# A two-layer hybrid trunk on one core: two modulation jobs moved into the projection, two into the merge, and activation tables called early

## The chip, the cores and the metric

The kernel runs on one core of one Trainium2 chip. The metric is device time in microseconds (us) of one execution, as the median of several. The engines are TensorE (PE), VectorE (DVE), ScalarE (ACT), GpSimd (POOL) and SyncE (SP); SP and POOL issue the transfers, and each engine runs its own instruction stream in program order, waiting on semaphores where the program says so.

## The reference

Two layers over 256 latent and 256 context tokens of width 1024; only the latent tokens are returned, so layer 1 computes the second halves of its stages for the latent tokens alone.

```python
mod = silu(c) @ w_ada[l] + b_ada[l]          # 6 * 1024 columns; the same with c_ctx for the context rows
sh1, sc1, gt1, sh2, sc2, gt2 = split(mod, 6)
h = rms(x, n1_g) * (1 + sc1) + sh1
z = h @ w_in                                  # 2944 columns: A, B and C below, and the gate g_r
o_a = gqa(rope(rms(q)), rope(rms(k)), v)      # A: 6 heads, 2 key heads
o_n = neighbourhood(q, k, v, rpb)             # B: 4 heads, learned position bias
o_r = retention(q, k, v, decay)               # C: 6 heads, both directions, chunks of 128
y = [head_norm(o_a), head_norm(o_n), head_norm(o_r) * silu(g_r)]
x = x + gt1 * (concat(y) @ w_out)
x = x + gt2 * moe(rms(x, n2_g) * (1 + sc2) + sh2)   # 16 experts, top 2
return rms(x, final_g)
```

## The kernel before

**Weights** are streamed by SP in blocks of up to 2 MB (512 columns of 1024 rows) through a ring of six slots, `sb_ring`. Block b lies in slot b % 6; `load` (L522) waits until the semaphore `w_used` shows that block b - 6 has been used, and `full(b)` is what a consumer waits for. The order of the blocks is the list `STREAM`: modulation jobs 0 to 5, six projection blocks of layer 0, modulation jobs 6 to 13, two blocks of the out projection, jobs 14 to 20, the expert blocks, then the same for layer 1 with jobs 21 to 23. While a projection runs, slot 5 holds the rounded copies of its weights (`win_hi`, `win_lo`); the number of the block that would lie there is left out, a "hole".

**A modulation job** makes 512 columns of `mod` for both conditioning rows. `ada_parts` (L609) is 8 matmuls, four of them side by side in 32 columns of the array each, into one PSUM bank. A copy on VectorE (L1521) or ScalarE (L1240 in retention, L1419 in the router) brings the four partial sums into the used-up ring slot, `ada_total` (L615) adds them with one more matmul and frees the slot, and `ada_biased` (VectorE, L1442 with 2x512) adds the bias. The rows are stored to HBM by POOL, to be read back as columns or as rows broadcast over the partitions. Jobs 0 to 3 make shift and scale of the first norm; 4 and 5 make the gate `gt1`; 6 to 11 are what the second norm and `gt2` need, 12 and up belong to layer 1. Jobs 0 to 3 (`ADA_START`) run at the start, 4 and 5 (`ADA_NORM`) right behind the transposes of the shift and scale rows, 6 to 11 (`ADA_RET`) two to each head pair of retention, 12, 13 and 21 (`ADA_MERGE`) ahead of the out projection, and the rest around the router.

**The projection** keeps float32 accuracy with three matmuls for each product: L664 (high weights, high rows), L665 (low weights) and L666 (low rows). `win_rounds` (ScalarE, L1159) rounds a chunk of 128 rows of a block, and `win_rests` (VectorE, L1442) takes the rest; there are four buffers. The rows h come in by `rows_transposed` (TensorE, L633), `cols_moved` (scale and shift, four of eight blocks on ScalarE at L1133, four on VectorE at L1494), `cols_rounded` (ScalarE, L1142) and `cols_rest` (VectorE, L1442 with 128x1024). Passes: block 0 for token tiles 0 and 1, block 0 for tiles 2 and 3 (pass 1), then blocks 1 to 5 for all four. Tiles 2 and 3 are transposed halfway through the first pass.

**Retention** goes over three pairs of heads. ScalarE makes decay factors by Exp (`decays`, L1206 to L1211) and VectorE tables from them, `scores` (L764) and `output` (L780) run on TensorE, `kept` (ScalarE, L1216) copies the output, `output_transposed` (L789) and `moved` (ScalarE, L1221) put it back into `z`. In the first pair, behind the decays, ScalarE also makes Silu of the gate columns (L1233), which needs another table of functions (`ACT_TABLE_LOAD`).

**The merge**: ScalarE squares the head outputs of a token tile (L1401), VectorE sums them by head (L1710), ScalarE takes the root (L1409), VectorE scales the row by head and by `mix_g` (`merge_row`, from L1717 on), TensorE transposes it (L633), ScalarE (L1123) and VectorE (L1516) move the halves to `T`, and TensorE multiplies by `w_out` (`out_projection`, L822). The squares are written to `T`, so the first move to `T` waits for all sums. Jobs 12 and 13 run their partial products at its head, and their totals follow.

Norms take their root at L1105 on ScalarE (Sqrt), the router's softmax its Exp at L1416, the experts their Silu at L1255; each change of function set loads a table.

Of the kernel before, what the change touches and what calls it, by code (L numbers as in the profile page):

```python
# [11 lines left out]
ALU = mybir.AluOpType  # L12
# [42 lines left out]
def pieces(places):  # L55
# [8 lines left out]
N_ADA, N_WIN, N_WOUT, N_MOE = 12, 6, 2, 3 * N_EXP  # L64

ADA_START = range(0, 4)
ADA_NORM = range(4, 6)
ADA_RET = range(6, 12)
ADA_MERGE = [range(12, 14), range(21, 22)]
# [4 lines left out]
WIN0, WOUT0, MOE0 = [0] * DEPTH, [0] * DEPTH, [0] * DEPTH  # L74
STREAM = [("ada", ADA_START), ("ada", ADA_NORM), ("win", 0), ("ada", ADA_RET), ("ada", ADA_MERGE[0]), ("wout", 0),
          ("ada", ADA_ROUTE[0]), ("ada", ADA_SLOTS[0]), ("moe", 0), ("win", 1),
          ("ada", ADA_MERGE[1]), ("wout", 1), ("ada", ADA_ROUTE[1]), ("ada", ADA_SLOTS[1]), ("moe", 1)]
_b = 0
for _kind, _what in STREAM:
    if _kind == "ada":  # L80
        for _job in _what:
            _ada_first[_job] = _b
            _b += 1
    else:
        {"win": WIN0, "wout": WOUT0, "moe": MOE0}[_kind][_what] = _b

        _b += {"win": N_WIN + 1, "wout": N_WOUT, "moe": N_MOE}[_kind]
HOLES = [w + N_WIN - 1 for w in WIN0]
assert all(h % RING == RING - 1 for h in HOLES)
# [11 lines left out]
def win_block(l, n):  # L101

    return WIN0[l] + n + (n == N_WIN - 1)
# [142 lines left out]
def trunk(nc, g, out):  # L246
# [8 lines left out]
    with ExitStack() as ctx:  # L255
# [46 lines left out]
        eps = sb("eps", [P, 1])  # L302
# [45 lines left out]
        colT_mm = sem("colT_mm")  # L348
# [46 lines left out]
        def full(b):  # L395

            skipped = sum(h < b and h % RING == b % RING for h in HOLES)
            return w_full[b % RING], 16 * (b // RING + 1 - skipped)
# [3 lines left out]
        def modrow(job):  # L402

            if job < N_FIRST:
                return Z[0:2, job * HALF:(job + 1) * HALF]
# [15 lines left out]
        def ada_bank(job):  # L421

            return RET_ADA_BANK if job in ADA_RET else ROUTE_BANK.get(job, job % 2)

        ret_outT = z[:, :, R_K:R_K + P]

# [91 lines left out]
        def _(sp):  # L518
            def load(b, dst, src):
                if b >= RING:  # L520
                    sp.wait_ge(w_used, b - RING + 1)
# [20 lines left out]
            ada(ADA_NORM)  # L542
            for l in range(DEPTH):
                for n in range(N_WIN):
                    if l and n == 1:
# [47 lines left out]
        def _(pe):  # L593
            mm, tp = nc.tensor.matmul, nc.tensor.transpose

            def ada_parts(job):
# [4 lines left out]
                elif job in ADA_RET:  # L601
                    pe.wait_ge(ada_ev, job)
                elif job >= 2:
# [32 lines left out]
            def projection(l):  # L636
# [5 lines left out]
                else:  # L642
                    pe.wait_ge(ada_ev, ADA_NORM[-1] + 1)
                job = PROJ_BEFORE[l]
                for i, (n, tiles) in enumerate(PASSES):
                    tiles = [t for t in tiles if needed(l, t, n)]
                    pe.wait_ge(h_split, NT * l + tiles[-1] + 1)
                    if n >= 2:
# [23 lines left out]
                    if i:  # L672

                        pe.wait_ge(proj_mm, job)
                        pe.sem_inc(w_used, 2 if n == N_WIN - 1 else 1)
# [77 lines left out]
            def retention(l):  # L753
# [39 lines left out]
                for pair in range(N_RH // 2):  # L793
# [4 lines left out]
                    if l == 0:  # L798
# [3 lines left out]
                    if l == 0:  # L802
                        ada_total(ADA_RET[2 * pair])
                        output(pair, (2,))
                        ada_parts(ADA_RET[2 * pair + 1])
# [219 lines left out]

            pe.wait_ge(silu_c, 1)
# [10 lines left out]
            ada(ADA_NORM)  # L1037
            for l in range(DEPTH):
# [15 lines left out]
                for job in ADA_MERGE[l]:  # L1054
                    ada_parts(job)
                if l == 0:
# [40 lines left out]
        def _(act):  # L1097
# [3 lines left out]
            def square_sqrt(x, dst, k):  # L1101
# [3 lines left out]
                A(rstd[:, k:k + 1], ss[:, k:k + 1], ACT.Sqrt, bias=eps[:], scale=1.0 / D).then_inc(row_std, 1)  # L1105

# [89 lines left out]
            def retention(l):  # L1196
# [30 lines left out]
                for pair in range(N_RH // 2):  # L1227
# [3 lines left out]
                    if pair == 0:  # L1231
# [5 lines left out]
                    for r in (2 * pair, 2 * pair + 1):  # L1237
                        if l == 0:
                            act.wait_ge(ada_mm, ADA_RET[r] + 1)
                            A(ada_partial(ADA_RET[r]), ps[:, RET_ADA_BANK, :], ACT.Copy).then_inc(ada_kept, 1)  # L1240
# [1146 lines left out]
```

## Time and profile before

| | |
|---|---|
| three runs, us | 1328.74, 1325.2, 1324.93 |
| median, us | 1325.2 |
| profiled execution, us | 1326.44 |
| its span in the profile, us | 1324.6 |
| mean granted clock of TensorE | 0.909 of full speed |
| TensorE busy in matmuls | 1083.4 us (82%) |
| VectorE, ScalarE, POOL busy | 515.1 (39%), 345.6 (26%), 100.2 (8%) us |
| moved by DMA | 332.49 MB, mean 251 GB/s |

All starts below are microseconds from the begin of the span. In a timeline a row is a run of like instructions of one engine, with the start of the first, the time from there to the end of the last, the line, the tiles written and read, how many there are, and, in brackets, how long the engine had stood idle ahead of it and what ended that. A transfer's row in the chain of waits is the time from issue to landing. Stages of layer 0 by the rows: modulation to 51 us, projection from 59 us, attention from about 207 us, retention from 266 us, merge and out projection from 318 us, then router and experts; layer 1's projection lies near 789 us, its retention near 957 us, its out projection from 984 us.

### The profile page before, as it was taken

To read this page: it belongs to the slowest core of one execution; us is meant where nothing else is said; L and a number is where in the kernel's file an instruction comes from. 1 tells how busy PE (TensorE), PEld (TensorE's weight loads), DVE (VectorE), ACT (ScalarE), POOL (GpSimd) and SP (SyncE) were. 2 spreads that over 40 slices of the span, in tenths; PEclk is the share of its full clock that TensorE was granted. 3 is DMA by queue.
4 is the path that set the end of the run, shared out by engine and by line. 5 is a ranking of instruction groups with operands and counts; after the bars stand their busy time and mean duration, and the time that the engine had idled before them with its cause. 6 is when DMAs were issued, how large, how long until landed. Compare 5 with 4: busy or idle time off the path is not lost.

```text
span 1324.6 us, 14169 instructions
## 1 busy us (share of the span) xinstructions
PE 1083.4 (82%) x5532; PEld 618.6 (47%) x5532; DVE 515.1 (39%) x1066; ACT 345.6 (26%) x677; POOL 100.2 (8%) x160
## 2 busy tenths in 40 slices
PE   2799999977999499999778279999668588889993
PEld 0378785632446255553233168886434233333331
DVE  2543466655555424330000472466544602211122
ACT  2242227563021023330000352336621010000001
POOL 1100004100101210000000200001001110000000
PEclk9899999989996699999899678999868689999997
DMA  9961329029516889999999641009125199999990
GB/s 325 387 190 64 128 69 327 21 101 333 187 50 247 372 308 350 355 349 422 431 428 415 219 182 48 1 3 346 81 95 187 59 405 427 426 426 427 429 386 34
DMA packets 72810, 332.49 MB, mean 251 GB/s; under 512 B 8052, under 2 KB 10131, under 8 KB 60444
## 3 DMA queue, kind: packets, MB, share of 16 engines
q1 hardware_dynamic: 57888, 284.71, 54.8%
q0 software_dynamic: 13984, 43.90, 9.6%
q10 hardware_dynamic: 864, 2.87, 0.6%
q8 instruction: 49, 0.80, 0.3%
q14 instruction: 25, 0.20, 0.0%
HBM read 321.34 MB, written 17.85 MB: 256 GB/s over the span
## 4 chain that ended last, share of the span: by engine, by line
PE 55%; DMA 22%; DVE 12%; ACT 5%; issue 2%; SPq 2%; POOL 0%; DVEq 0%; POOLq 0%; ACTq 0%
DMA sb_ring<-in_w_exp 18%; PE ps L893 15%; PE ps L822 6%; PE ps L664 5%; PE ps L666 5%; PE ps L665 5%; DVE sb_r L1442 3%; SPq L522 2%; PE ps L730 2%; PE ps L702 2%; DVE sb_z L1442 2%; PE ps L609 2%; PE ps L717 2%; DMA sb_ring<-in_w_ada 2%; PE ps L831 1%
## 5 line engine op out<-in xcount | busy, mean ns | idle before, releaser
L893 PE MATMUL ps<-sb_ring,sb_z 128*32 128x512 f32 (+2 forms) x1344 | 281.1, 615 | 35.6 <-DMA sb_ring<-in_w_exp 31.0
L893 PEld LDWEIGHTS ps<-sb_ring,sb_z 128*32 128x32 f32 (+2 forms) x1344 | 105.0, 136 | 195.8 <-issue 195.4
L664 PE MATMUL ps<-sb_win_hi,sb_h_hi 128*128 128x512 f32 (+3 forms) x368 | 143.8, 391 | 19.1 <-DVE sb_win_lo L1442 17.0
L665 PE MATMUL ps<-sb_win_lo,sb_h_hi 128*128 128x512 f32 (+3 forms) x368 | 142.1, 386 | 0.0
L666 PE MATMUL ps<-sb_win_hi,sb_h_lo 128*128 128x512 f32 (+3 forms) x368 | 141.7, 385 | 0.0
L1442 DVE TENSOR_TENSOR sb_win_lo<-sb_ring,sb_win_hi 128x512 fp32r<-128x512 f32 (+1 forms) x112 | 73.0, 671 | 121.1 <-ACT sb_win_hi L1159 121.1
L934 PE MATMUL ps<-sb_ring,sb_r 128*32 128x512 f32 (+1 forms) x576 | 98.0, 626 | 16.9 <-DMA sb_ring<-in_w_exp 15.5
L1159 ACT ACTIVATE sb_win_hi<-sb_ring 128x512 fp32r<-128x512 f32 (+1 forms) x112 | 66.8, 614 | 145.1 <-PE ps L666 145.1
L822 PE MATMUL ps<-sb_ring,sb_transposed 128*128 128x512 f32 x192 | 88.5, 619 | 4.3 <-ACT sb_transposed L1123 2.7
L664 PEld LDWEIGHTS ps<-sb_win_hi,sb_h_hi 128*128 128x128 f32 x368 | 73.3, 199 | 35.9 <-issue 13.8
L1248 ACT ACTIVATE sb_z<-ps 128x512 f32<-128x512 f32 x19 | 11.3, 597 | 267.7 <-PE ps L867 267.7
L1442 DVE TENSOR_TENSOR sb_z<-sb_z,ps 128x512 f32<-128x512 f32 (+2 forms) x21 | 13.6, 647 | 171.5 <-PE ps L893 171.4
L609 PE MATMUL ps<-sb_ring,sb_c_col 128*32 128x512 f32 x384 | 56.1, 704 | 29.0 <-DMA sb_ring<-in_w_ada 28.5
L665 PEld LDWEIGHTS ps<-sb_win_lo,sb_h_hi 128*128 128x128 f32 x368 | 73.7, 200 | 11.3
L666 PEld LDWEIGHTS ps<-sb_win_hi,sb_h_lo 128*128 128x128 f32 x368 | 73.3, 199 | 11.9
L934 PEld LDWEIGHTS ps<-sb_ring,sb_r 128*32 128x32 f32 (+1 forms) x576 | 33.8, 128 | 79.0 <-issue 77.3
L822 PEld LDWEIGHTS ps<-sb_ring,sb_transposed 128*128 128x128 f32 x192 | 37.6, 199 | 50.8 <-issue 46.3
L633 PE MATMUL ps<-sb_constants,sb_r 128*128 128x128 f32 x144 | 26.0, 343 | 42.1 <-DVE sb_r L1487 27.5
L1987 DVE SCALAR_TENSOR_TENSOR sb_z<-ps,sb_r,sb_z 128x512 f32<-128x512 f32 x16 | 12.0, 751 | 106.5 <-PE ps L934 106.5
L633 PEld LDWEIGHTS ps<-sb_constants,sb_r 128*128 128x128 f32 x144 | 22.8, 205 | 50.3 <-DVE sb_r L1487 28.6
L1178 ACT ACTIVATE sb_r<-ps,sb_soft 128x512 f32<-128x512 f32 (+1 forms) x60 | 37.0, 617 | 29.4 <-DVE sb_soft L1627 28.1
L1970 DVE COPY sb_z<-ps 128x512 f32<-128x512 f32 x11 | 7.6, 691 | 93.4 <-PE ps L934 85.3
(221 smaller groups left out, 1331.0 us busy)
## 6 DMA issues: line engine op xcount, KB each, us to landing
sb_ring<-in_w_exp SPq DMA_DIRECT2D x96, 2048.0 KB, 17.6
sb_ring<-in_w_ada SPq DMA_DIRECT2D x24, 2048.0 KB, 16.8
sb_ring<-in_w_in SPq DMA_DIRECT2D x10, 2048.0 KB, 20.4
sb_ring<-in_w_out SPq DMA_DIRECT2D x4, 2048.0 KB, 12.8
y_scratch<-in_zeros POOLq DMA_DIRECT2D x11, 512.0 KB, 15.8
y_scratch<-sb_z POOLq DMA_DIRECT2D x11, 512.0 KB, 10.5
sb_z<-mod_scratch POOLq DMA_DIRECT2D x10, 512.0 KB, 5.2
sb_ring<-in_w_in SPq DMA_DIRECT2D x2, 1536.0 KB, 7.1
```

Of the source, the lines that this page charges most:

```text
L522: sp.dma_start(dst, src).then_inc(full(b)[0], 16)
L609: last = mm(ps[j:j + 32, ada_bank(job), :], c_col[:, k, :], w[:, k, :], start=(k < 4), stop=(k >= 4))
L633: last = tp(ps[:, 2 + 2 * (n % 2) + half, q * P:(q + 1) * P], src[:, 4 * half + q, :], ident)
L664: mm(o, x_hi, w_hi[:, lo:hi], start=(k == 0), stop=False)
L665: mm(o, x_hi, w_lo[:, lo:hi], start=False, stop=False)
L666: last = mm(o, x_lo, w_hi[:, lo:hi], start=False, stop=(k == KD - 1))
L822: last = mm(ps[:, 6 + half, :], T[:, k, t * P:(t + 1) * P], w[:, k, :], start=(k == 0), stop=(k == KD - 1))
L893: last = mm(ps[at, m, :], xgT[n % 2][:, k, at], ring[:, blocks[half] % RING, k * F:(k + 1) * F], start=(k == 0), stop=(k == KD - 1))
L934: last = mm(ps[at, 2 + c, :], act_pair[n % 2][:, k, at], ring[:, blocks[half] % RING, k * D + c * HALF:k * D + (c + 1) * HALF], start=(k = ...
L1159: A(win_hi[:, u % WIN_UNITS, 0:c], ring[:, b % RING, k * c:(k + 1) * c], ACT.Copy).then_inc(win_rounded, 1)
L1178: A(R2[:, 0, (n % 2) * HALF:(n % 2) * HALF + cols], ps[:, SCORE_BANK[n % 4], 0:cols], ACT.Exp, bias=soft[:, 0, n % 8:n % 8 + 1], accum_out ...
L1442: return V.tensor_tensor(o, a, b, op)
```

## The change

- **Stream and start of layer 0.** The first projection block goes ahead of the blocks of jobs 4 and 5, so the order is jobs 0 to 3, projection block 0, jobs 4 and 5, projection blocks 1 to 5. Block numbers begin at 2, so that the hole still falls on slot 5; it now lies in front of block 3 of the projection. Jobs 4 and 5 run inside the projection: partial products behind pass 1, totals after the second chunk of the next pass, in banks 6 and 7. For that, tiles 0 and 1 of the first pass are evicted earlier, and their evictions wait for the store of the rows of jobs 0 to 3 only (evictions of pass n = 4 wait for those of 4 and 5). Job 5's row lies elsewhere, so the bias load is split in two, and POOL stores jobs 4 and 5 after spreading the position bias. In layer 0 tiles 2 and 3 are transposed after the first chunk, not after the fourth.
- **Rounding of tiles 2 and 3**, both layers: both scalings first, then both roundings.
- **Retention** of layer 0 has jobs 6 to 9, two to each of the first two pairs. Silu is made in the second pair of three instead of the first, behind the decays and ahead of `moved(0)`, in both layers.
- **Merge** of layer 0 has jobs 10 to 13 in banks 0, 1, 4, 5. Partial products and totals alternate; the copies of the partial sums are on ScalarE. The squares go to the key columns of `z`, with two sums for a tile instead of one, so the first move to `T` doesn't wait for all sums. The out projection waits for the bias adds of all four jobs.
- **Tables.** `table_ready(f)` runs f on one column ahead of where it is needed: Sqrt in the last pair of retention ahead of `kept`, Exp before the wait for the router's maximum, Silu behind that Exp, Sqrt behind layer 1's last expert tile.

```diff
-ADA_RET = range(6, 12)
-ADA_MERGE = [range(12, 14), range(21, 22)]
+ADA_RET = range(6, 10)
+ADA_MERGE = [range(10, 14), range(21, 22)]
+MERGE_BANK = {10: 0, 11: 1, 12: 4, 13: 5, 21: 1}
-STREAM = [("ada", ADA_START), ("ada", ADA_NORM), ("win", 0), ("ada", ADA_RET), ("ada", ADA_MERGE[0]), ("wout", 0),
+STREAM = [("ada", ADA_START), ("win", 0, 0), ("ada", ADA_NORM)] + [("win", 0, n) for n in range(1, N_WIN)] + [
...
@@ PE, projection
-                else:
-                    pe.wait_ge(ada_ev, ADA_NORM[-1] + 1)
+                        if l == 0 and n == 2:
+                            pe.wait_ge(ada_ev, ADA_NORM[-1] + 1)
+                        if l == 0 and n == 1 and k == 2:
+                            for ada_job in ADA_NORM:
+                                ada_total(ada_job)
-                        if i == 0 and k == KD // 2:
+                        if i == 0 and k == (KD // 2 if l else 1):
+                    if l == 0 and i == 1:
+                        pe.wait_ge(proj_act, 1)
+                        pe.wait_ge(proj_dve, 1)
+                        for ada_job in ADA_NORM:
+                            ada_parts(ada_job)
...
@@ PE, start and merge
-            ada(ADA_NORM)
-                for job in ADA_MERGE[l]:
+                jobs = ADA_MERGE[l]
+                for job in jobs:
                     ada_parts(job)
-                if l == 0:
-                    pe.wait_ge(ada_ev, ADA_RET[-1] + 1)
-                for job in ADA_MERGE[l]:
-                    ada_total(job)
+                    if len(jobs) > 1 and job > jobs[0]:
+                        ada_total(job - 1)
                 rows_transposed(ROWS_BEFORE[l, "merge"])
+                ada_total(jobs[-1])
+                if nq > 2:
+                    pe.wait_ge(ada_ev, jobs[-1] + 1)
...
@@ ACT, retention
-                    if pair == 0:
+                    if pair + 2 == N_RH // 2:
                         for t in range(q_tiles(l)):
                             last = A(z[:, t, R_G:], z[:, t, R_G:], ACT.Silu)
+                    if pair == N_RH // 2 - 1:
+                        table_ready(ACT.Sqrt)
                     kept(pair)
...
@@ ACT, columns of tiles 2 and 3 (layer 0 with the weight rounds between)
-                for t in (2, 3):
-                    cols_moved(l, t)
-                    cols_rounded(l, t)
+                    cols_moved(l, 2)
+                    cols_moved(l, 3)
+                cols_rounded(l, 2)
+                cols_rounded(l, 3)
...
@@ ACT, merge
+                merge_squares(0)
+                merge_squares(1)
+                merge_std(0)
+                parts_kept(0)
+                if nq > 2:
+                    merge_squares(2)
+                merge_std(1)
+                parts_kept(1)
+                parts_kept(2)
+                parts_kept(3)
+                rows_moved(ROWS_BEFORE[l, "merge"], 0)
...
@@ DVE, merge
-                for job in ADA_MERGE[l]:
-                    ada_parts_kept(job)
                 merge_sums(l, 0)
                 merge_row(l, 0)
-                for t in range(1, nq):
-                    merge_sums(l, t)
-                dve.wait_ge(mg_ss, sum(q_tiles(m) for m in range(l)) + nq)
+                merge_sums(l, 1)
                 rows_moved(n, 0)
                 merge_row(l, 1)
-                rows_moved(n + 1, 1)
-                for job in ADA_MERGE[l]:
+                for job in ADA_MERGE[l][:2]:
                     ada_biased(job)
                 if nq > 2:
+                    merge_sums(l, 2)
+                for job in ADA_MERGE[l][2:]:
+                    ada_biased(job)
+                rows_moved(n + 1, 1)
...
@@ ACT, router and end
+                table_ready(ACT.Exp)
                 act.wait_ge(rt_max, l + 1)
                 A(rtmp[:, 0:nq * N_EXP], rtmp[:, 0:nq * N_EXP], ACT.Exp).then_inc(rt_exp, 1)
+                table_ready(ACT.Silu)
                     overflow(act, l, ov_tile(l), lambda: act.wait_ge(back_x, 4 * TILES[1]))
+                    table_ready(ACT.Sqrt)
...
@@ POOL, start
-            dma(Z[0:2, 0:N_FIRST * HALF], bcast(g["b_ada"][0, 0:N_FIRST * HALF], 2)).then_inc(in_brow_first, 16)
+            dma(Z[0:2, 0:5 * HALF], bcast(g["b_ada"][0, 0:5 * HALF], 2)).then_inc(in_brow_first, 16)
+            dma(modrow(5), bcast(g["b_ada"][0, 5 * HALF:6 * HALF], 2)).then_inc(in_brow_first, 16)
```

## Rows read from the trace of the kernel before

**Rows 1.** The page's chain that ended last, its shares of the span by engine:
```profile
PE 55%; DMA 22%; DVE 12%; ACT 5%; issue 2%; SPq 2%; POOL 0%; DVEq 0%; POOLq 0%; ACTq 0%
```

**Rows 2.** The chain of waits, 20 to 60 us; start, duration, what:
```profile
...
23.06 5.29 SPq L522
28.40 20.22 DMA sb_ring<-in_w_ada
...
```

**Rows 3.** Timeline of TensorE, 0 to 100 us:
```profile
...
48.75 1.92 PE L609 MATMUL ps<-sb_ring,sb_c_col 128*32 128x512 f32 x16 [1.59 <-DMA sb_ring<-in_w_ada]
50.47 1.02 PE L615 MATMUL ps<-sb_ring,sb_constants 128*2 128x512 f32 x2
...
59.18 0.77 PE L664 MATMUL ps<-sb_win_hi,sb_h_hi 128*128 128x512 f32 x1 [5.23 <-DVE sb_win_lo L1442]
...
76.37 0.47 PE L664 MATMUL ps<-sb_win_hi,sb_h_hi 128*128 128x512 f32 x1 [2.25 <-DVE sb_win_lo L1442]
...
89.43 0.47 PE L664 MATMUL ps<-sb_win_hi,sb_h_hi 128*128 128x512 f32 x1 [0.30 <-DVE sb_win_lo L1442]
...
```

**Rows 4.** Timelines of all engines in layer 0: bias rows, retention, merge:
```profile
...
196.91 9.88 POOL L511 DMA_DIRECT2D sb_r<-bias_scratch  x16 [132.74 <-PE ps L666]
...
231.15 2.28 DVE L1442 TENSOR_TENSOR sb_r<-sb_r,sb_constants 128x2048 f32<-128x2048 f32 x1
...
281.73 1.28 ACT L1233 ACT_TABLE_LOAD   x1
283.02 1.76 ACT L1233 ACTIVATE sb_z<-sb_z 128x384 f32<-128x384 f32 x4
...
285.32 1.87 PE L615 MATMUL ps<-sb_ring,sb_constants 128*2 128x512 f32 x2 [2.70 <-ACT sb_ring L1240]
...
298.95 1.95 PE L780 MATMUL ps<-sb_z 128*64 128x256 f32 x16 [1.19 <-ACT sb_z L1221]
...
317.54 0.60 ACT L1221 ACTIVATE sb_z<-ps 128x512 f32<-128x512 f32 x1 [1.21 <-PE ps L789]
...
321.87 1.22 DVE L1710 TENSOR_REDUCE sb_head_ss<-sb_transposed 128x16 f32<-128x1024 f32 x1
323.56 0.25 DVE L1717 RECIPROCAL sb_head_rstd<-sb_head_rstd 128x16 f32<-128x16 f32 x1 [0.47 <-ACT sb_head_rstd L1409]
...
327.37 1.97 PE L633 MATMUL ps<-sb_constants,sb_r 128*128 128x128 f32 x8 [4.46 <-DVE sb_r L1442]
...
332.04 9.30 PE L822 MATMUL ps<-sb_ring,sb_transposed 128*128 128x512 f32 x16 [2.71 <-ACT sb_transposed L1123]
...
342.99 1.29 DVE L1442 TENSOR_TENSOR sb_r<-ps,sb_r 2x512 f32<-2x512 f32 x2
...
349.77 7.11 PE L822 MATMUL ps<-sb_ring,sb_transposed 128*128 128x512 f32 x16 [0.67 <-DVE sb_x L1442]
...
```

**Rows 5.** Timelines of TensorE and ScalarE in layer 1:
```profile
...
788.93 0.30 PE L664 MATMUL ps<-sb_win_hi,sb_h_hi 128*128 128x128 f32 x1 [1.53 <-DVE sb_win_lo L1442]
...
957.00 0.61 ACT L1206 ACTIVATE sb_r<-sb_constants,sb_log_decay 128x384 f32<-128x384 f32 x1 [0.31 <-DVE sb_r L1687]
...
962.48 1.98 PE L780 MATMUL ps<-sb_z 128*64 128x256 f32 x8 [3.96 <-ACT sb_z L1221]
...
983.67 9.44 PE L822 MATMUL ps<-sb_ring,sb_transposed 128*128 128x512 f32 x16 [0.90 <-issue]
...
```

**Rows 6.** Timeline of ScalarE at the end:
```profile
...
1306.99 1.28 ACT L1105 ACT_TABLE_LOAD   x1
...
```

**Rows 7.** Windows: us, PE, PEld, DVE, ACT, POOL busy, PEclk, DMA share, GB/s:
```profile
...
80.00:81.00 1.00, 1.00 (x4) 0.79 (x4) 0.10 (x1) 0.02 (x1) 0.00 (x0) 0.79 0.80 262
```

**Rows 8.** Timelines of ScalarE and VectorE ahead of the first projection matmul:
```profile
...
45.69 2.91 ACT L1133 ACTIVATE sb_r<-ps,sb_norm_cols 128x128 f32<-128x128 f32 x8 [20.46 <-DVE sb_norm_cols L1468]
...
55.95 2.48 DVE L1442 TENSOR_TENSOR sb_h_lo<-sb_r,sb_h_hi 128x1024 fp32r<-128x1024 f32 x2
56.11 1.06 ACT L1142 ACTIVATE sb_h_hi<-sb_r 128x1024 fp32r<-128x1024 f32 x1 [0.82 <-DVE sb_r L1494]
...
```

More of the change, by code:

```diff
@@ L83 @@
             _b += 1
-    else:
[L85 to L89, printed above, removed]
+    elif _kind == "win":
+        if _b % RING == RING - 1:
+            HOLES.append(_b)
+            _b += 1
+        WIN_AT[_what].append(_b)
+        _b += 1
+    else:
+        {"wout": WOUT0, "moe": MOE0}[_kind][_what] = _b
+        _b += {"wout": N_WOUT, "moe": N_MOE}[_kind]
+assert len(HOLES) == DEPTH and all(w[0] < h < w[-1] for w, h in zip(WIN_AT, HOLES))
 ADA_BLOCK = tuple(_ada_first)
@@ L395, in full @@
         def full(b):
-            skipped = sum(h < b and h % RING == b % RING for h in HOLES)
+            skipped = sum(h < b and h % RING == b % RING for h in [*range(FIRST_BLOCK), *HOLES])
             return w_full[b % RING], 16 * (b // RING + 1 - skipped)
@@ L404, in modrow @@
             if job < N_FIRST:
-                return Z[0:2, job * HALF:(job + 1) * HALF]
+                at = job * HALF if job < N_FIRST - 1 else (NT - 1) * IN_COLS + 4 * HALF
+                return Z[0:2, at:at + HALF]
             return R3[ada_at(job):ada_at(job) + 2, 1, (job % 2) * HALF:(job % 2 + 1) * HALF]
@@ L421, in ada_bank, with merge_sq @@
         def ada_bank(job):
[L423 removed]
+            if job in ADA_NORM:
+                return proj_bank(0, job - ADA_NORM[0])
+            return RET_ADA_BANK if job in ADA_RET else {**ROUTE_BANK, **MERGE_BANK}.get(job, job % 2)
         ret_outT = z[:, :, R_K:R_K + P]
+        def merge_sq(t):
+            return z[:, t, R_K:R_K + 768], z[:, t, A_K:A_K + 256]
         def probsT(n):
@@ L520, in load @@
                 if b >= RING:
-                    sp.wait_ge(w_used, b - RING + 1)
+                    free = next((WIN_AT[l][-1] for l in range(DEPTH) if HOLES[l] == b - RING), b - RING)
+                    sp.wait_ge(w_used, free + 1)
                 sp.dma_start(dst, src).then_inc(full(b)[0], 16)
@@ L602, in ada_parts @@
                     pe.wait_ge(ada_ev, job)
+                elif job in MERGE_BANK:
+                    pe.wait_ge(ada_ev, 10 if job < 14 else job - 1)
                 elif job >= 2:
@@ L797, in retention @@
                         output_transposed(pair - 1)
-                    if l == 0:
+                    more = l == 0 and 2 * pair < len(ADA_RET)
+                    if more:
                         ada_parts(ADA_RET[2 * pair])
@@ L1373, in _ @@
                         A(hr[:, :, 0:8], hss[:, :, 0:8], ACT.Sqrt, bias=eps[:], scale=1.0 / HD).then_inc(qk_std, 1)
-                    if job % 2 == 0:
-                        act.wait_ge(proj_mm, job + 1)
-                        for lo, hi in needed(l, t, n):
-                            last = A(z[:, t, n * HALF + lo:n * HALF + hi], ps[:, proj_bank(n, t), lo:hi], ACT.Copy)
-                        last.then_inc(proj_act, 1)
+                    if l == 0 and n == 4:
+                        act.wait_ge(mod_out_first, 48)
+                    if job % 2 == 0 and job:
+                        evicted(i)
                 def pairs_moved(group):
@@ L1594, in projection @@
                             qk_norm(l, tile)
-                    if job % 2 == 1:
-                        dve.wait_ge(proj_mm, job + 1)
-                        for lo, hi in needed(l, t, n):
-                            last = V.tensor_copy(z[:, t, n * HALF + lo:n * HALF + hi], ps[:, proj_bank(n, t), lo:hi])
-                        last.then_inc(proj_dve, 1)
+                    if l == 0 and n == 4:
+                        dve.wait_ge(mod_out_first, 48)
+                    if job % 2 == 1 and job > 1:
+                        evicted(i)
             def bias(l):
```

158 lines of the change are left out of this document (109 added, 49 removed).

## The prediction

> **What bounds the kernel now.** I read the chain that ended last first: TensorE carries over half of it and DMA a fifth [rows 1]. The DMA part lies in the two expert stages, where blocks arrive later than they are used; the change touches neither their number nor their order, so they only move as a whole, by what the stages ahead of them gain or lose. I then read four places. (a) The start: the chain runs through the stream of 2 MB blocks, one every 5.3 us, down to the sixth modulation block, which lands at 28.40 + 20.22 = 48.62 [rows 2]. TensorE then stands for 5.23 us before the first projection matmul at 59.18, and for 2.25 us before pass 1 at 76.37 [rows 3]. (b) Retention and merge of layer 0, 266 to 332 us: no DMA wait, but ScalarE, VectorE and TensorE hand work to one another [rows 4]. (c) The same in layer 1, and pass 1 of its projection [rows 5]. (d) The end: a table load of 1.28 us lies on the chain between Square and Sqrt of the last norm [rows 6]. The granted clock is the fifth thing: after a stop TensorE runs at 1.2 GHz, the lower of its two levels, for a while: the stop before 76.37 is followed by a clock that rises only at 80.4 [rows 3, 7], and the 16 matmuls at 332.04 take 9.30 us [rows 4] where later ones of their kind take 7.0.
>
> **Start of layer 0.** The first projection block changes places with jobs 4 and 5, so it lands two blocks (10.6 us) earlier, at about 43.3 [rows 2]. It isn't the next bound: ScalarE's eight scalings end at 45.69 + 2.91 = 48.60 as before [rows 8], since jobs 0 to 3 and the column transposes ahead of them don't move. Without the work of jobs 4 and 5 between, VectorE's half is done as early. The first rounding (1.06) ends at 49.7, the two residuals (2.48) at 52.2, and the first matmul follows 0.75 later, as it does from 58.43 to 59.18 now [rows 3, 8]: 52.9, a gain of 6.2. Pass 0 then has the same 48 matmuls, 16 transposes and warm-up, 14.9 us. Its third and fourth token tiles are now transposed after chunk 0 instead of chunk 3, so their rounding ends ahead of the last matmul by my count of 0.6 us: the stop of 2.25 us goes, and with it the low clock that it brings, about 3.4 us at half speed up to 80.4, 1.7 us lost [rows 7]; 0.30 more goes ahead of pass 2 at 89.43 [rows 3]. Both jobs now stand between pass 1 and chunk 2 of pass 2, where TensorE has no other gap: two times 1.72 for the partial products (48.75 to 50.47) and 1.02 for the total, 5.5 us [rows 3]. Sum: 6.2 + 2.25 + 1.7 + 0.3 - 5.5 = **+5.0**, between 3 (the clock comes back a microsecond or two later) and 6.
>
> What the moves queue behind them: ScalarE and VectorE evict tiles 0 and 1 early so that the jobs find banks 6 and 7 free; these evictions wait for the store of the rows of jobs 0 to 3, on which nothing of the change bears and which has the whole of pass 0 to land. POOL no longer waits for job 5, so it spreads the bias some 12 us earlier, on top of the block stream. Block 1 of the projection would land at 48.62 + 10.6 = 59.2, or 5.3 later if the spread halved the stream's speed for one block, and is needed in the second half of pass 1, at about 74: cost nothing; without that cover, up to 5.3. SP's blocks 3, 4 and 5 of the projection, and two more modulation blocks behind the last pass, are released later, but each 10 us or more before its use. The last two share the engines with the bias rows of the attention: these are all issued by 206.8 and used at 231.15 [rows 4], 24 us later, against 10.6 us of blocks more. The extra bias load at POOL's head costs 0.5 us of a queue that is waited for by nobody there.
>
> **Layer 0, retention.** Silu and its table load (1.28 + 1.76) leave the first pair, where TensorE stood 2.70 us for the copy behind them and then ran at the low clock [rows 4]. They return in the second pair behind the last exponentials, whose table need not be loaded again, but ahead of the copy that TensorE waits for there. By my replay the outputs of that pair start at 298.2, not 298.95, a gain of 0.75. The third pair loses two modulation jobs, 2 x (1.72 + 1.02) = 5.5 [rows 3]. Retention thus ends at 311.9 instead of 318.14: +6.2.
>
> **Layer 0, merge.** Four jobs now, and the copies of their partial sums moved from VectorE to ScalarE, where all but the first stand behind the root of tile 1. That root waits for VectorE's sums of tile 1, and these stand behind the scaling of row 0. From 311.9: squares 1.4 and sums 1.3 (one reduce of 1.22 is now two), root 0.4, row 0 3.75 (323.56 to 327.31), sums of tile 1 1.3, root and copy 0.9: 321.0. TensorE: total 0.95, last partial products 1.72, total 1.0, transposes 1.0: 325.7. Then the out projection waits for all four bias adds, since jobs 12 and 13 lie in banks 4 and 5 that row 1's transposes overwrite. Ahead of the adds VectorE has a copy (0.7), row 1 (3.75) and a sum (1.25), then the adds (4 x 0.65): 334.0 against 332.04 [rows 4]. So merging costs 8.2 of the 6.2 won: **-2.0**. TensorE also has gaps of about 2.9 us (296) and 2.5 us (319); a gap of 2.70 brought the low clock at 285 [rows 4], one of 1.19 didn't at 299. No row decides these two: each costs 0 to 2 us; I take 1.8 for both together: **-1.8**. The warm-up of the out projection itself (9.30 us) stays.
>
> **Layer 1.** Pass 1 of the projection waits 1.53 us for a residual behind two roundings that wait in turn; moving both tiles' scalings ahead of both roundings removes it: **+1.5**, between 0 and 2. In retention the exponentials wait for VectorE at 957.00, later than both table loads end, so taking Silu away ahead of them gains nothing; put behind them it stands ahead of the copy that TensorE already awaits 3.96 us at 962.48 [rows 5]: 1.28 + 0.94 = -2.2. In the merge one VectorE copy goes (+0.9), and the total of job 21 now runs while TensorE warms up: the first out projection took 9.44 us, of which some 2.4 were low clock [rows 5]; I put +1.0 on that, between 0 and 2. Together **-0.3**.
>
> What a table load costs is shown by the row: 1.28 us, the next ACTIVATE right behind it at 283.02 [rows 4]. The Trainium skill (ScalarE: Activation LUTs, What ACT_TABLE_LOAD costs) states about 2.66 us with the drain; by it layer 1 would lose 1.4 more and the end gain 1.4 more, so the sum would stay.
>
> **End.** Sqrt's table is called right after the last expert tile, some 10 us before its use: **+1.3** [rows 6]. The other early calls lie in waits already: nothing.
>
> **Sum.** 5.0 - 2.0 - 1.8 + 1.5 - 0.3 + 1.3 = 3.7 us. The profiled execution took 1326.44 (span 1324.6), 1.24 above the median of the three runs, 1325.2. So 1322.7 against that execution, 1321.5 against the median. The scatter of these runs is about 0.3%, or 4 us, and a smaller change can't be told from none: the bound is 1321.2.
>
> **Rivals.**
> 1. The two gaps don't lower the clock: 1.8 more, 1319.7. For it: the gap of 1.19 at 298.95, behind which 16 matmuls took 1.95. Against it: the gap of 2.70 at 285.32, behind which two took 1.87 and not 1.0 [rows 4].
> 2. Silu behind the last exponential is a gain in both layers, because ScalarE has room there: 2.2 is not lost and a table load of 1.28 less counts, 1318.0. Against it: the 3.96 us that TensorE waits for exactly this engine [rows 5]. The rule beside it is the Trainium skill's (ScalarE: Activation LUTs, Table sets: the hidden batching unit): do all of one set before the next; this trace agrees on the count of loads, not on what lies on the path.
> 3. Slower: the low clock lasts through the merge jobs. It starts in the gap before the second pair's outputs, and the matmuls of the jobs, with waits between them, don't end it. Outputs and jobs after that gap cost 2 us more, and from 318.5 each total, product and transpose takes double, another 7.4, in place of my 1.8: 3.7 - 7.6 = -3.9, or 1329.1. It decides when TensorE is still at 1.2 GHz at 311.
> 4. The change doesn't do what it says at the start: the first matmul stays near 59 because something else than jobs 4 and 5 holds it (the scalings, the stores, or the block itself late), while their 5.5 us are paid: 3.7 - 6.2 = -2.5, 1327.7. Against it: the scalings end at 48.60 in the rows.
>
> **How the numbers follow.** Forecast 0.44 (its own range 1319 to 1324, a third of it under 1321.2), rival 1 0.22, rival 2 0.08, rival 3 0.14, rival 4 0.12. Faster by over 0.3%: 0.15 + 0.22 + 0.08 = 0.45. Slower (over 1329.2): half of rival 3, 0.07. The rest, 0.48, is within. The range runs from 1317.5 to 1328.0, which leaves out most of rival 3 and a little below.
>
> **What would show it.** First projection matmul at 52.9, no stop at pass 1, 5.5 us of jobs before chunk 2 of pass 2; Silu between the decays and the copy in the second pair of both layers; out projection of layer 0 some 2 to 4 us later than now when counted from the end of the attention; in layer 1 the second pair's output 2.2 later counted likewise; no table load at the end. I am wrong if the out projection starts earlier than now, counted so, or if the experts' stretch changes its length by more than a microsecond or two.

## The result and the profile after

| | before | after |
|---|---|---|
| median, us | 1326.12 (4 runs, 1324.93 to 1328.74) | 1315.51 (4 runs, 1314.91 to 1317.81) |
| ratio, 95% interval | | 0.9927, 0.9904 to 0.9950 |
| profiled execution, its span, us | 1326.44, 1324.6 | 1314.91, 1313.1 |
| TensorE busy, us; mean granted clock | 1083.4; 0.909 | 1074.2; 0.916 |

The change gains 10.6 us (0.8%), forecast were 3.7 and a range down to 1317.5. The forecast named the direction; its size and its range missed. The spans of the two profiled executions differ by 11.5 us. How far the profiled execution after runs ahead of the one before, at the same instruction in both timelines of TensorE:

| instruction | before | after | ahead, us |
|---|---|---|---|
| first projection matmul, layer 0 | 59.18 | 54.55 | 4.63 |
| last one ends | 196.35 | 193.14 | 3.21 |
| last transpose of retention ends | 317.50 | 308.05 | 9.45 |
| first out projection | 332.04 | 331.64 | 0.40 |
| last one ends | 394.05 | 392.59 | 1.46 |
| first expert matmul | 456.82 | 454.87 | 1.95 |
| first projection matmul, layer 1 | 764.06 | 763.97 | 0.09 |
| last one ends | 892.11 | 883.38 | 8.73 |
| last transpose of retention ends | 972.42 | 963.89 | 8.53 |
| first out projection | 983.67 | 975.06 | 8.61 |
| last one ends | 1014.59 | 1004.29 | 10.30 |
| last matmul ends | 1304.86 | 1294.28 | 10.58 |

What layer 0 wins up to the end of retention it loses again in its merge, so nearly all of what is left at the end comes in one stage, the projection of layer 1: 128.05 us long before, 119.41 after. The chain that ended last is made as in [rows 1]; its shares by engine after:

```profile
PE 56%; DMA 21%; DVE 12%; ACT 5%; issue 3%; SPq 2%; POOL 0%; DVEq 0%; POOLq 0%; ACTq 0%
```

It shows nothing of the gain, as TensorE is as busy at half speed as at full. Timeline of TensorE of the kernel after, columns as in [rows 3]; the first four rows answer to [rows 3], the next three to [rows 4], the rest to [rows 5]:

```profile
54.55 0.77 PE L687 MATMUL ps<-sb_win_hi,sb_h_hi 128*128 128x512 f32 x1 [7.37 <-DVE sb_win_lo L1527]
66.11 0.39 PE L689 MATMUL ps<-sb_win_hi,sb_h_lo 128*128 128x512 f32 x1
...
80.51 3.64 PE L629 MATMUL ps<-sb_ring,sb_c_col 128*32 128x512 f32 x32 [0.41 <-PE ps L689]
...
89.75 1.88 PE L635 MATMUL ps<-sb_ring,sb_constants 128*2 128x512 f32 x4
...
295.02 1.95 PE L808 MATMUL ps<-sb_z 128*64 128x256 f32 x16 [2.83 <-ACT sb_z L1263]
...
317.75 1.01 PE L635 MATMUL ps<-sb_ring,sb_constants 128*2 128x512 f32 x1 [2.67 <-ACT sb_ring L1473]
...
331.64 8.61 PE L853 MATMUL ps<-sb_ring,sb_transposed 128*128 128x512 f32 x16 [7.44 <-DVE sb_r L1527]
...
786.43 0.30 PE L687 MATMUL ps<-sb_win_hi,sb_h_hi 128*128 128x128 f32 x1
...
956.00 1.98 PE L808 MATMUL ps<-sb_z 128*64 128x256 f32 x8 [6.21 <-ACT sb_z L1263]
...
975.06 7.76 PE L853 MATMUL ps<-sb_ring,sb_transposed 128*128 128x512 f32 x16
```

In layer 0 the steps are where the prediction put them: no stop ahead of pass 1 (the longest inside the projection, ahead of the jobs, is 0.41 us), the jobs' 5.5 us behind pass 1 and behind the second chunk, and a stop of 7.44 us ahead of the out projection, released by a bias add (VectorE L1527). At 786.43 the bracket of [rows 5] is gone: pass 1 of layer 1 follows without a stop. What went with that stop is seen in windows of 786 to 808 us, first of the kernel before, then of the kernel after (columns as in [rows 7]; the clock is the third number from the end):

```profile
786.00:790.00 4.00, 2.47 (x17) 1.92 (x15) 3.04 (x5) 3.18 (x6) 0.00 (x0) 1.00 0.00 0
790.00:796.00 6.00, 6.00 (x33) 6.00 (x31) 3.93 (x6) 3.43 (x6) 0.00 (x0) 0.53 0.00 0
796.00:802.00 6.00, 5.70 (x19) 4.76 (x19) 2.08 (x3) 1.44 (x3) 0.00 (x0) 0.50 0.40 117
802.00:804.00 2.00, 2.00 (x6) 1.58 (x5) 0.00 (x0) 0.13 (x1) 0.00 (x0) 0.50 1.06 393
804.00:808.00 4.00, 4.00 (x19) 3.25 (x18) 1.25 (x2) 1.13 (x2) 0.00 (x0) 0.99 0.08 28
```

```profile
786.00:790.00 4.00, 4.00 (x35) 3.71 (x34) 4.00 (x8) 3.16 (x5) 0.00 (x0) 1.00 0.00 0
790.00:796.00 6.00, 5.70 (x34) 4.94 (x34) 3.34 (x7) 3.14 (x5) 0.00 (x0) 1.00 0.42 132
796.00:802.00 6.00, 6.00 (x28) 4.96 (x27) 1.95 (x3) 1.26 (x2) 0.00 (x0) 1.00 0.37 134
802.00:804.00 2.00, 2.00 (x11) 1.65 (x10) 0.12 (x1) 0.52 (x1) 0.00 (x0) 1.00 0.00 0
804.00:808.00 4.00, 4.00 (x19) 3.34 (x18) 2.18 (x4) 1.40 (x4) 0.00 (x0) 1.00 0.01 2
```

Before, TensorE runs at 1.2 GHz from 790.4 to 804.1, though it is busy through nearly all of it: 13.7 us, of which half, 6.9, is lost. With the stop of 1.53 that is 8.4 of the 8.64 us that the stage gains. The end, on ScalarE: the load of Sqrt's table ends 11 us ahead of its use, and not right ahead of it as in [rows 6]:

```profile
1283.88 1.28 ACT L1147 ACT_TABLE_LOAD   x1 [0.37 <-issue]
...
1296.42 0.29 ACT L1138 ACTIVATE sb_row_rstd<-sb_row_ss,sb_eps 128x1 f32<-128x1 f32 x1
```

### The profile page after: what moved, and what is told of

Read it like the earlier page. It is cut to its first block, busy times and chain, and to the rows that moved or that the text cites. A ratio compares the mean times of both kernels' runs of the same rounds, so it can differ in the third digit from the quotient of the medians.

```text
span 1313.1 us, 14195 instructions
## 1 busy us (share of the span) xinstructions
PE 1074.2 (82%) x5532; PEld 613.2 (47%) x5532; DVE 513.0 (39%) x1069; ACT 346.3 (26%) x691; POOL 101.1 (8%) x162
## 4 chain that ended last, share of the span: by engine, by line
PE 56%; DMA 21%; DVE 12%; ACT 5%; issue 3%; SPq 2%; POOL 0%; DVEq 0%; POOLq 0%; ACTq 0%
DMA sb_ring<-in_w_exp 18%; PE ps L924 16%; PE ps L853 6%; PE ps L687 5%; PE ps L689 5%; PE ps L688 5%; DVE sb_r L1527 4%; PE ps L758 2%; PE ps L730 2%; PE ps L629 2%; PE ps L653 2%; DVE sb_z L1527 2%; PE ps L745 2%; SPq L539 2%; DMA sb_ring<-in_w_ada 2%
## 5 line engine op out<-in xcount | busy, mean ns | idle before, releaser
L924 PE MATMUL ps<-sb_ring,sb_z 128*32 128x512 f32 (+2 forms) x1344 | 285.8, 628 | 35.2 <-DMA sb_ring<-in_w_exp 30.7
L687 PE MATMUL ps<-sb_win_hi,sb_h_hi 128*128 128x512 f32 (+3 forms) x368 | 139.5, 379 | 17.2 <-DVE sb_win_lo L1527 15.1
L688 PE MATMUL ps<-sb_win_lo,sb_h_hi 128*128 128x512 f32 (+3 forms) x368 | 137.8, 375 | 0.0
L689 PE MATMUL ps<-sb_win_hi,sb_h_lo 128*128 128x512 f32 (+3 forms) x368 | 137.8, 374 | 0.0
L1527 DVE TENSOR_TENSOR sb_win_lo<-sb_ring,sb_win_hi 128x512 fp32r<-128x512 f32 (+1 forms) x112 | 72.9, 671 | 114.1 <-ACT sb_win_hi L1201 113.8
L687 PEld LDWEIGHTS ps<-sb_win_hi,sb_h_hi 128*128 128x128 f32 x368 | 70.3, 191 | 33.1 <-DVE sb_h_lo L1527 13.4
L629 PE MATMUL ps<-sb_ring,sb_c_col 128*32 128x512 f32 x384 | 60.4, 736 | 28.8 <-DMA sb_ring<-in_w_ada 27.3
L1527 DVE TENSOR_TENSOR sb_z<-sb_z,ps 128x512 f32<-128x512 f32 (+2 forms) x21 | 13.6, 646 | 176.5 <-PE ps L924 176.5
L688 PEld LDWEIGHTS ps<-sb_win_lo,sb_h_hi 128*128 128x128 f32 x368 | 70.3, 191 | 10.7
L689 PEld LDWEIGHTS ps<-sb_win_hi,sb_h_lo 128*128 128x128 f32 x368 | 70.0, 190 | 11.2
## 6 DMA issues: line engine op xcount, KB each, us to landing
y_scratch<-sb_z POOLq DMA_DIRECT2D x11, 512.0 KB, 10.6
```

Of the source, the lines that this page charges most:

```text
L629: last = mm(ps[j:j + 32, ada_bank(job), :], c_col[:, k, :], w[:, k, :], start=(k < 4), stop=(k >= 4))
L687: mm(o, x_hi, w_hi[:, lo:hi], start=(k == 0), stop=False)
L688: mm(o, x_hi, w_lo[:, lo:hi], start=False, stop=False)
L689: last = mm(o, x_lo, w_hi[:, lo:hi], start=False, stop=(k == KD - 1))
L924: last = mm(ps[at, m, :], xgT[n % 2][:, k, at], ring[:, blocks[half] % RING, k * F:(k + 1) * F], start=(k == 0), stop=(k == KD - 1))
L1527: return V.tensor_tensor(o, a, b, op)
```

## The experiments

Theory 1: the step that moves tile 3's scaling ahead of tile 2's rounding in layer 1 takes away a stop, and with it a long low clock that the stop had brought. The rival: that low clock was an accident of one execution. Two more questions were open: whether what layer 0 wins reaches the end (1.95 us ahead at the first expert, 0.09 at layer 1), and whether the 7.44 us ahead of the out projection are the wait for the adds. Times below are medians; the kernel before stood beside each group at 1325.9, 1326.9 and 1324.4 us.

**The step undone in the kernel after** (VectorE likewise with `cols_rest`):

```diff
                     cols_moved(l, 2)
+                    cols_rounded(l, 2)
                     cols_moved(l, 3)
+                    cols_rounded(l, 3)
                 else:
...
-                cols_rounded(l, 2)
-                cols_rounded(l, 3)
+                if l == 0:
+                    cols_rounded(l, 2)
+                    cols_rounded(l, 3)
```

> The kernel after, with one step undone: in layer 1 tile 2 is scaled and rounded before tile 3 is scaled, as before. Theory 1: the stop of TensorE ahead of pass 1 of layer 1 (1.53 us in the kernel before) is what brought the low clock from 790.4 to 804 there, so undoing the order costs the stop and some 6.9 us of half speed: first projection matmul to last in layer 1 takes 128 us as before, not 119.4, and the time goes from 1315.5 to about 1324. Rival: that low clock was an accident of one execution; then the stop alone comes back, 1.5 us, about 1317, and the projection of layer 1 takes some 121 us.

1327.8 us over 10 runs, ratio to before 1.000 (0.998 to 1.002). Projection of layer 1: 128.10 us. The whole gain is gone, and more than the 8.7 of the expectation. The profiled execution was the slowest of the ten (1333.0): in it retention of layer 1 took 35.4 us, not 33.2, and attention and retention of layer 0 took 1.6 us more each, as the low clock fell otherwise there. Whether that holds for the other nine isn't shown. TensorE's row ahead of pass 1:

```profile
795.54 0.30 PE L687 MATMUL ps<-sb_win_hi,sb_h_hi 128*128 128x128 f32 x1 [1.88 <-DVE sb_win_lo L1530]
```

**The step alone, in the kernel before** (VectorE likewise):

```diff
-                for t in (2, 3):
-                    cols_moved(l, t)
-                    cols_rounded(l, t)
+                if l:
+                    cols_moved(l, 2)
+                    cols_moved(l, 3)
+                    cols_rounded(l, 2)
+                    cols_rounded(l, 3)
+                else:
+                    for t in (2, 3):
+                        cols_moved(l, t)
+                        cols_rounded(l, t)
```

> The kernel before, with this step alone: in layer 1 both scalings ahead of both roundings. Theory 1 (the stop brings the low clock): 8.7 us less, about 1317.0 against 1325.7 for the kernel before, with a granted clock of 1.00 throughout from 785 to 885 us. Rival (accident): 1.5 us less, about 1324. What is left between this run and the kernel after (1315.5) is what all other parts of the change are worth at the end: theory 1 expects 1 to 2 us, of which the table at the end is 0.9.

1319.2 us, ratio 0.9953 (0.9932 to 0.9974): 6.7 of the 10.6 us with one step out of the whole change; projection of layer 1 119.68 us. Theory 1 in both directions; but what was changed is an order, and not yet the stop alone. By these medians the rest of the change is worth 3.9 us, where the forecast had 2.2.

**The stop brought back by other means.** ScalarE rounds tile 2 of layer 1 two or three times, each behind the one before; the order stays that of after.

```diff
+                if l and t == 2:
+                    for again in range(2):      # 1 in the other run
+                        A(h_hi[:, :, t * P:(t + 1) * P], row, ACT.Copy).then_inc(h_again, 1)
+                        act.wait_ge(h_again, again + 1)
                 A(h_hi[:, :, t * P:(t + 1) * P], row, ACT.Copy).then_inc(h_round, 1)
```

> The kernel after, in which ScalarE rounds tile 2 of layer 1 twice, so that the order of scaling and rounding stays as in after, but the residual comes some 1.3 us later and TensorE stops ahead of pass 1 for about 1.3 us (1.53 in the kernel before). Theory 1, the stop itself brings the long low clock there: projection of layer 1 in 127 to 128 us and the time 7 to 8.5 us longer, about 1323. Rival, it is the order or the length of the work that lies ahead of it, not the stop: 1.3 us longer, about 1317.

Twice: the stop was 0.34 us, not 1.3, since VectorE's scaling of tile 3 hid the rest; no low clock, 120.41 us, 1317.3 us. That decided nothing.

> The kernel after, in which ScalarE rounds tile 2 of layer 1 three times. Rounding twice had delayed TensorE by 0.34 us only, as VectorE's scaling of tile 3 hid the rest, and the clock stayed at 2.4 GHz. A third rounding adds some 1.25 us more, so TensorE stops ahead of pass 1 for about 1.6 us, between the 1.53 of the kernel before and the 1.88 of the run with the old order. Theory 1, the stop itself brings the long low clock: 1.2 GHz from some 1.5 us behind the stop for about 13.7 us, projection of layer 1 in 128 us, time about 1324. Rival, the old order does it and not the stop: projection in 121 us, time about 1317.

Three times: 1325.7 us, projection 127.75 us, and the low clock is back with after's order. TensorE's row ahead of pass 1, then the windows behind it:

```profile
791.33 0.30 PE L687 MATMUL ps<-sb_win_hi,sb_h_hi 128*128 128x128 f32 x1 [1.86 <-DVE sb_win_lo L1531]
```

```profile
792.00:798.00 6.00, 6.00 (x30) 6.00 (x30) 3.75 (x6) 2.75 (x5) 0.00 (x0) 0.50 0.01 1
798.00:804.00 6.00, 5.70 (x22) 5.14 (x22) 2.77 (x4) 2.28 (x4) 0.00 (x0) 0.50 0.11 25
804.00:806.00 2.00, 2.00 (x7) 1.55 (x6) 0.00 (x0) 0.00 (x0) 0.00 (x0) 0.68 1.04 392
```

So at this place the stop brings it: with 0.34 us the clock stays at 2.4 GHz, with 1.53, 1.86 and 1.88 it stands at 1.2 GHz for some 13.7 us. Each length was traced once, and the medians (1317.3 with the short stop; 1324 to 1328 with the long ones) go with it.

**More work in layer 0.** The out projection of its last tile is computed twice.

```diff
-                    for k in range(KD):
+                    for again in range(2 if l == 0 and t == NT - 1 else 1):
+                        for k in range(KD):
...
```

> The kernel after, with the out projection of the last token tile of layer 0 computed twice on TensorE: 16 products of 0.44 us more, 7.0 us on the path to the router of layer 0. Theory 1: time that layer 0 gains or loses ahead of the experts passes through them, and the 2 us that the profiled pair shows lost there (from 1.95 ahead at the first expert product to 0.1 behind at layer 1) are scatter of the block stream; then 7.0 us more at the end, about 1322.5. Rival: the experts' stage is paced by its stream so that it absorbs what is ahead of it; then 0 to 3 us more, 1315.5 to 1318.5, and layer 1 starts no later than 757.

1331.5 us, 16 more than after. The 7.0 of the expectation was half of the addition: the edit repeats both halves of the tile, and each is 16 matmuls in the profile; the out projection took 74.72 us, not 60.95, so 13.8 were added. All of it reached the end. The experts' stage doesn't absorb; from the first expert matmul to layer 1 it took between 307.1 and 311.4 us in all traces, 307.24 in that of before and 309.62 in the step alone, whose layer 0 is the same, and 309.10 and 307.12 in two traces of the kernel after: the 1.9 us lost there are scatter.

**The kernel after again,** beside the next two.

> The kernel after itself, on the chip of this group of runs, to have its time beside theirs and a second trace. All theories: 1315.5, within 3 us; projection of layer 1 in some 119.5 us at a granted clock of 1.00 behind 790, first projection matmul of layer 0 between 52.6 (modulation as early as in the kernel before) and 54.6 us.

1315.4 us, ratio 0.992 (0.990 to 0.994); first projection matmul at 53.85, projection of layer 1 119.82 us.

**The wait for the adds moved behind the first half of the out projection:**

```diff
-                if nq > 2:
-                    pe.wait_ge(ada_ev, jobs[-1] + 1)
+                def next_row(t):
+                    if t + 1 < nq:
+                        if t == 0 and nq > 2:
+                            pe.wait_ge(ada_ev, jobs[-1] + 1)
+                        rows_transposed(ROWS_BEFORE[l, "merge"] + t + 1)
...
-                    out_projection(l, t, lambda: rows_transposed(ROWS_BEFORE[l, "merge"] + t + 1) if t + 1 < nq else None)
+                    out_projection(l, t, lambda: next_row(t))
```

> The kernel after, with one line moved: TensorE waits for the four bias adds of the merge of layer 0 behind the first half of the first out projection, not ahead of it. Theory 1: the stop of 7.44 us ahead of the out projection was this wait alone, the moved rows being there at 324.3; the out projection starts near 324.5, the adds (331.6) are done when the first half is, and all that follows comes 6 to 7 us earlier, about 1309. Rival: the stop only moves between the halves, as row 1 and the adds stand in VectorE's way in any case, or the clock falls; then 0 to 3 us, about 1314.

1305.9 us (four runs, 1302.3 to 1311.6), 9.5 less than after beside it. From the end of retention to the out projection 16.19 us, not 23.59: the 7.4 us were this wait. TensorE's rows: the first half right behind the transposed row, the wait for the adds (done at 330.2) nearly hidden:

```profile
322.75 7.13 PE L853 MATMUL ps<-sb_ring,sb_transposed 128*128 128x512 f32 x16
330.30 1.13 PE L653 MATMUL ps<-sb_constants,sb_r 128*128 128x128 f32 x8 [0.42 <-issue]
331.27 7.03 PE L853 MATMUL ps<-sb_ring,sb_transposed 128*128 128x512 f32 x16
```

**The merge reordered:** the same, with the copies of all four jobs ahead of the root of tile 1, and the four adds ahead of row 1.

```diff
                 merge_std(0)
                 parts_kept(0)
+                parts_kept(1)
                 if nq > 2:
                     merge_squares(2)
+                parts_kept(2)
+                if nq > 2:
+                    parts_kept(3)
                 merge_std(1)
-                parts_kept(1)
-                parts_kept(2)
-                parts_kept(3)
...
                 rows_moved(n, 0)
+                if nq > 2:
+                    for job in ADA_MERGE[l]:
+                        ada_biased(job)
                 merge_row(l, 1)
-                for job in ADA_MERGE[l][:2]:
-                    ada_biased(job)
+                if nq == 2:
+                    ada_biased(ADA_MERGE[l][0])
                 if nq > 2:
                     merge_sums(l, 2)
-                for job in ADA_MERGE[l][2:]:
-                    ada_biased(job)
```

> The kernel after, with the merge of layer 0 reordered: ScalarE copies the partial sums of all four jobs ahead of the root of tile 1, VectorE adds the four biases ahead of scaling row 1, and TensorE waits for these adds behind the first half of the first out projection, not ahead of it. Theory 1: the stop of 7.44 us ahead of the out projection is this order's and goes almost whole, and the totals come some 4 us earlier; the out projection starts near 321 instead of 331.6, and since TensorE is busy through it, the router starts 8 to 10 us earlier and the time falls to about 1306. Rival (the experts' stage absorbs): the router starts as much earlier, but layer 1 starts near 754 as before and the time stays within 2 us of 1315.5.

1302.1 us, ratio 0.9806 (0.9769 to 0.9842). Retention's end to out projection 11.60 us, less than before's 14.54 although it has two jobs more; no stop over 0.72 us is left there, and no low clock. Theory 1; the rival falls: the out projection starts 10.3 us earlier than in after, and the time is 13.3 us shorter.

**Silu back in the first pair of heads,** on top of that, in layer 1 alone and in both layers:

```diff
-                    if pair + 2 == N_RH // 2:
+                    if pair == (0 if l else 1):     # pair == 0 in the other run
```

> The merge of layer 0 reordered as in the run before (1302.1), and in layer 1 Silu back in the first pair of heads, as in the kernel before; layer 0 keeps it in the second. Theory 1: Silu and its table load stood ahead of the copy that the second pair's output waits for, 2.2 us, so retention of layer 1 takes some 30.8 us instead of 33.3 and the time falls to about 1300. Rival: what the copy gains, the low clock behind it takes back, as the pair before and after (33.03 and 33.24 us) suggests; then 1302.

> The reordered merge (1302.1) with Silu in the first pair of heads in both layers, as in the kernel before. By the prediction layer 0 loses 0.75 (the second pair waits for Exp's table again) and TensorE stops 2.7 us behind Silu in the first pair; layer 1 gains 2.2, of which the low clock has taken all but 0.25 in the run with Silu moved in layer 1 alone (1300.8). Theory 1: layer 0's retention 45 us instead of 44.3 and about 1301.5. Rival: the stop of 2.7 us in the first pair brings the low clock under the modulation jobs, as in the kernel before at 285 us, and retention takes 46 us or more, 1303.

1300.8 and 1299.5 us, ratios 0.9807 (0.9788 to 0.9826) and 0.9799 (0.9765 to 0.9833). In layer 1 the second pair's output came 23.10 us behind the first scores, not 25.35: the 2.25 us of the prediction are there, but retention took 33.11, not 33.36, as the clock stayed low longer behind it. In layer 0 retention took 45.28 us with Silu first and 44.31 with Silu second, behind attentions of the same length. Which of the three reordered kernels is fastest these runs don't tell; all three beat both kernels.

**Without the early table calls:**

```diff
-                    if pair == N_RH // 2 - 1:
-                        table_ready(ACT.Sqrt)
...
-                table_ready(ACT.Exp)
...
-                table_ready(ACT.Silu)
...
-                    table_ready(ACT.Sqrt)
```

> The kernel after without its four early table calls. The prediction: the one at the end gives 1.3 us, the others nothing, so 1316.7, with the last root 1.3 later behind the last expert product. By the trace of after, where VectorE's last step came 0.93 us earlier against the last product than before: 1316.3. Rival: the early Sqrt in the last pair of retention is what keeps its load out of the merge; then the merges of both layers lose 1.3 each and it is 1319.

1317.7 us (ten runs, 1314.5 to 1324.8) against 1315.4. From the start of TensorE's last group of matmuls to the start of VectorE's last step 9.46 us, not 8.18: 1.28. In layer 1 from retention to the out projection 12.26 us, not 11.17: the load in the merge, hidden behind VectorE's sums in the kernel before, is on the path in the new order. (At the end of the out projection 0.6 of these 1.1 are left against after.)

Layer 0's merge is no longer than in after (23.14, after 23.59), and yet the load is on its path too. From the end of retention to the second total of the jobs (the row behind the stop of 2.67 us) it is 10.79 us here and 9.70 in after. The same stop then brought no low clock, so that from it to the transposes of row 0 it is 2.81 us at 2.4 GHz, and 4.35 in after, at 1.2; from there to the out projection 9.54 in both. TensorE's rows, first of this run, then of after:

```profile
316.94 0.59 PE L635 MATMUL ps<-sb_ring,sb_constants 128*2 128x512 f32 x1 [2.67 <-ACT sb_ring L1471]
...
319.75 1.16 PE L653 MATMUL ps<-sb_constants,sb_r 128*128 128x128 f32 x8
```

```profile
317.75 1.01 PE L635 MATMUL ps<-sb_ring,sb_constants 128*2 128x512 f32 x1 [2.67 <-ACT sb_ring L1473]
...
322.10 1.16 PE L653 MATMUL ps<-sb_constants,sb_r 128*128 128x128 f32 x8
```

So by the traces the rival holds in both layers, at 1.1 us each.

## Why the prediction was wrong

Step by step, in microseconds gained (measured: the two profiled executions):

| step | forecast | measured |
|---|---|---|
| start of layer 0 | +5.0 (3 to 6) | +3.2; 3.0 to 5.1 in the eleven traces with this start |
| layer 0, retention | +6.2 | +6.2 |
| layer 0, merge to out projection, without the next line | -8.2 | -7.5 |
| two gaps' low clock | -1.8 | -1.5, behind the second alone |
| layer 0, out projection | 0 | +1.1 |
| layer 1, pass 1 of the projection | +1.5 (0 to 2) | +8.6 |
| layer 1, retention | -2.2 | -0.2 |
| layer 1, merge and out projection | +1.9 | +1.8 |
| router and experts, both layers | 0 | -1.1 |
| end | +1.3 | +0.9 |

**The step that failed** is "Pass 1 of the projection waits 1.53 us for a residual behind two roundings that wait in turn; moving both tiles' scalings ahead of both roundings removes it: +1.5, between 0 and 2". The mechanism was right, the term mis-sized: it counted the stop and not the low clock behind it, which was in the trace of before, 13.7 us long, and is worth 6.9. The same prediction had counted just that in layer 0, where the stop of 2.25 us had a low clock of 3.4 us behind it. Had it read the clock behind the second stop too, its sum would have been 3.7 + 6.9 = 10.6, and 1325.2 - 10.6 = 1314.6 against 1315.5 measured. That this comes so near is luck: the other steps missed by -1.8 to +2.0 and nearly cancel. The bounds failed with it: an end of 2 for a stop of 1.5 says that nothing hangs on a stop but its length.

**What held.** The start went by the mechanism forecast; the first matmul came at 54.55 and not 52.9 because the modulation ahead of it began 0.56 later and its last job ran at the low clock (3.33 us instead of 1.92); in the reordered merge, where it began at 21.48 and that job took 1.92, it came at 52.57. So rival 4 fell. Retention of layer 0 ended within 0.1 of the forecast length, and the out projection waited for the adds as described. The price of that wait stood in the prediction; that it could be moved behind the first half was not seen.

The low clock of the two gaps came to 1.5 (4.35 - 2.81) against 1.8: the gap of 2.83 us brought none, the one of 2.67 brought one that delays row 0's transposes, and VectorE waits for these (6.43 us, up to 323.29) before row 1 and the adds.

**What held by its parts only.** In layer 1 the second pair's output is 2.25 us later, as forecast, but less low clock than in the trace of before lay behind it and gave 2.0 back. Where Silu stands doesn't decide that alone: with Silu in the first pair this retention took 33.03 us in before, 33.11 and 32.97 in the two reordered kernels, and 30.73 in the step alone; with Silu in the second pair it took 33.24 in after. Against the 30.73 the whole 2.2 of the forecast is there. Merge and out projection of layer 1 met their sum by luck: up to the out projection 0.1 was gained and not 0.9, within it 1.7 and not 1.0. That the clock would take such terms either way was rivals 1 and 3; neither looked at layer 1's projection, where it mattered. Rivals 1 and 2 lie nearer in time (1319.7 and 1318.0), but not by what they said: one gap did lower the clock, and in layer 1 the output that waits for ScalarE came 2.25 us later. The Trainium skill (ScalarE: Activation LUTs, Table sets: the hidden batching unit) says to batch calls by set, which would put Silu behind the last Exp. This case agrees on the count of loads, which went down by one in each layer, and on the time in layer 0 alone (44.31 against 45.28 us of retention). The load itself was 1.28 us in every row, and 1.28 is what taking away the call at the end costs.

**Where it was also too small:** "the other early calls lie in waits already: nothing" holds against the kernel before; in the new order the early Sqrt keeps 1.1 us off the path in the merge of each layer.

## What to carry to other kernels

For each stop of TensorE that a change removes or adds, read the granted clock behind it in that place; the stop's own length can be the small part (1.5 of 8.4 us here). Where a wait guards a bank against a later writer, put it ahead of that writer, not ahead of the whole loop: one line, 7.4 us of stop in the trace. A gain of a stage is worth what its end shows at the next stage; layer 0's 9.45 us at the end of retention had become 0.40 within one merge.

## What the runs showed of the hardware

The low clock behind a stop isn't of one length, nor does the longer stop bring the longer one: 2.83 us of stop at 295.02 brought none, 2.25 at 76.37 in the kernel before 3.4 us, 1.86 ahead of pass 1 of layer 1 some 13.7 us, with TensorE busy nearly all through it. Nor does the same stop always bring it: the 2.67 us in the merge of layer 0 brought 3.4 us of low clock in after, and none in the kernel without the early table calls. What decides was not tried. Kernels with the same instructions up to that point differed in attention and retention of layer 0 by 1.6 us each (70.6 and 72.2, 44.3 and 45.9 us, the longer ones together, in three of the eleven traces).
